# The gated residual sum of eight token tiles moved from VectorE to GpSimd

### What does this kernel compute?

```python
mix = jnp.concatenate([attn, sgu], axis=-1) @ p['w_o']
x = x + gate_a * _rms(mix, p['g_attn_post'])          # the sum in question
h = _rms(x, p['g_ffn_pre']) * (1.0 + scale_f) + shift_f
f = jnp.square(jax.nn.relu(h @ p['w_ff1'])) @ p['w_ff2']
x = x + gate_f * _rms(f, p['g_ffn_post'])
```

### Which lines change?

The residual sum of the tiles of S and P0 is made on GpSimd: one operation scales `otmp` by the reciprocal root, a second adds `x1`. The sums stand in LOADS between the transfers. P1 stays on VectorE with its one fused operation. A second part lets each half of a key bank be copied out by either engine (`Ke`, `Ko` in ON_ACT; before, the even head was always VectorE's and the odd head always ScalarE's). WORK, ON_ACT and LOADS are put in a new order throughout.

```diff
 LOADS = [
-    "m.2 bs m.1 m.3 lat.0 lat.1 uqr c ctx x.O m.6 v ones m.4 u m.5 m.7 x.P0 m.10 m.8 m.9 m.11 o x.P1 r.S r.P0.0 w2.0 w1.1 w1.0 r.P0.1 w2.1 w1.3 w1.2 w2.3",
-    "w1.4 w2.2 w1.5 w2.4 w2.5 w1.6 w1.7 w2.6 w2.7",
+    "m.2 bs m.1 m.3 lat.0 lat.1 c ctx uqr x.O v u ones m.6 m.4 m.5 x.P0 m.7 m.10 m.8 m.9 m.11 o x.P1 r.S fin.S.0 fin.S.1 fin.S.2 fin.S.3 r.P0.0 w2.0 w1.0",
+    "w1.1 fin.P0.0 w2.1 r.P0.1 fin.P0.1 w1.3 w1.2 w2.2 w1.5 fin.P0.2 w1.4 w2.3 w2.4 fin.P0.3 w2.5 w1.6 w1.7 w2.6 w2.7",
 ]
...
+    x1_pool = sig("x1_pool")
+    ON_POOL = ("S", "P0",)
+
+    def x1_at(g, t):
+        return (x1_pool if g in ON_POOL else x1_dve).at((g, t))
...
+    def key_on_act(g, h, c0):
+
+        return on_act("%s.%s.%d.%d" % ("Ko" if h % 2 else "Ke", g, h // 2, c0))
...
         def out_proj(g, t, half):
...
             if half == 0 and t >= 2:
-                dve.wait_ge(*x1_dve.at((g, t - 2)))
+                dve.wait_ge(*x1_at(g, t - 2))
...
                 if g != "S":
-                    dve.wait_ge(*x1_dve.at(({"P0": "S", "P1": "P0"}[g], 3)))
+                    dve.wait_ge(*x1_at({"P0": "S", "P1": "P0"}[g], 3))
...
     def pool_program(pool):
...
+        def finish(g, t):
+            sl, o = SLOT[g] + t, 40 + 4 * t
+            pool.wait_ge(*stats_act.at((("o", g, t), "rstd")))
+            pool.wait_ge(*x1_in[sl].at("x"))
+            pool.wait_ge(*o_bank(g, t, 1).out_dve.at(("o", g, t, 1)))
+            pool.tensor_scalar(out=otmp[t % 2][:, :], in0=otmp[t % 2][:, :], scalar1=stat[:, o + 3:o + 4], scalar2=None, op0=ALU.mult).then_inc(x1_pool.mark((g, t, "scaled")))
+            pool.wait_ge(*x1_pool.at((g, t, "scaled")))
+            pool.tensor_tensor(out=x1[sl][:, :], in0=otmp[t % 2][:, :], in1=x1[sl][:, :], op=ALU.add).then_inc(x1_pool.mark((g, t)))
...
         table = {"m": modulation, "lat": latents, "ctx": context, "v": gate_v, "u": gate_u, "c": combined, "uqr": rotated, "bs": bias_rows, "ones": ones, "x": inputs_of,
-                 "o": output_weights, "r": residual, "w1": first_weights, "w2": second_weights}
+                 "o": output_weights, "fin": finish, "r": residual, "w1": first_weights, "w2": second_weights}
```

More of the change, by code:

```diff
@@ L62 @@
 WORK = [
[23 rows of a table removed]
[23 rows of a table added]
 ]
 ON_ACT = """
-V.P0.0 V.P0.2 V.P0.3 V.P1.1 V.P1.3 V.S.0 V.S.1 V.S.3 V.S.5 V.S.9 aT.P0.0 aT.P0.1 aT.P0.2 aT.P0.3 aT.P1.1 aT.P1.3 aT.S.1 aT.S.2 cT.P0.1 cT.P1.0 cT.P1.1
-cT.S.0 h.O.0 h.O.5 h.O.6 h.P0.3 h.P0.6 lat.O.0 lat.O.1 lat.O.2 lat.O.3 lat.P0.1 lat.P0.3 lat.P1.0 lat.P1.2 q.P0.2 q.P0.3 q.P1.1 q.P1.2 q.P1.3 q.P1.4
-q.P1.5 q.S.0 q.S.2 q.S.4 q.S.6
+Ke.P1.2.0 Ke.S.2.768 Ko.P0.0.0 Ko.P0.1.0 Ko.P0.3.0 Ko.P1.1.0 Ko.P1.2.0 Ko.P1.3.0 Ko.S.0.512 Ko.S.0.768 Ko.S.1.0 Ko.S.1.512 Ko.S.2.0 Ko.S.2.512
+Ko.S.3.0 Ko.S.3.768 V.P0.1 V.P0.2 V.P0.3 V.P1.1 V.P1.3 V.S.1 V.S.3 V.S.5 aT.P0.0 aT.P0.1 aT.P0.2 aT.P1.0 aT.P1.1 aT.S.0 aT.S.2 cT.P0.1 cT.P1.0 cT.P1.1
+cT.S.0 h.O.0 h.O.5 h.P0.0 h.P0.2 lat.O.1 lat.O.2 lat.O.3 lat.P0.0 lat.P0.1 lat.P0.2 lat.P0.3 lat.P1.0 lat.P1.2 q.P0.2 q.P0.4 q.P0.7 q.P1.2 q.P1.4
+q.P1.5 q.P1.6 q.P1.7 q.S.0 q.S.3 q.S.4 q.S.5
 """.split()
 LOADS = [
-    "m.2 bs m.1 m.3 lat.0 lat.1 uqr c ctx x.O m.6 v ones m.4 u m.5 m.7 x.P0 m.10 m.8 m.9 m.11 o x.P1 r.S r.P0.0 w2.0 w1.1 w1.0 r.P0.1 w2.1 w1.3 w1.2 w2.3",
-    "w1.4 w2.2 w1.5 w2.4 w2.5 w1.6 w1.7 w2.6 w2.7",
+    "m.2 bs m.1 m.3 lat.0 lat.1 c ctx uqr x.O v u ones m.6 m.4 m.5 x.P0 m.7 m.10 m.8 m.9 m.11 o x.P1 r.S fin.S.0 fin.S.1 fin.S.2 fin.S.3 r.P0.0 w2.0 w1.0",
+    "w1.1 fin.P0.0 w2.1 r.P0.1 fin.P0.1 w1.3 w1.2 w2.2 w1.5 fin.P0.2 w1.4 w2.3 w2.4 fin.P0.3 w2.5 w1.6 w1.7 w2.6 w2.7",
 ]
@@ L744, in scores @@
                     kb = bank("K.%s.%d.%d" % (g, h // 2, c0))
-                    pe.wait_ge(*(kb.out_act if h % 2 else kb.out_dve).at(("K", g, h // 2, c0)))
+                    pe.wait_ge(*(kb.out_act if key_on_act(g, h, c0) else kb.out_dve).at(("K", g, h // 2, c0)))
             if i == 3:
@@ L748, in scores @@
                 kb = bank("K.S.%d.768" % (h // 2))
-                pe.wait_ge(*(kb.out_act if h % 2 else kb.out_dve).at(("K", "S", h // 2, 768)))
+                pe.wait_ge(*(kb.out_act if key_on_act("S", h, 768) else kb.out_dve).at(("K", "S", h // 2, 768)))
             if g == "S":
@@ L985, in keys @@
             m, b = width(c0), bank("K.%s.%d.%d" % (g, p, c0))
+            own = [i for i in range(2) if key_on_act(g, 2 * p + i, c0)]
+            if not own:
+                return
             act.wait_ge(*b.full.at(("K", g, p, c0)))
@@ L988, in keys @@
                 act.wait_ge(*S[S_LAST % 2].full.at(("s", S_LAST)) if p == 3 else S[P0_V_LAST % 2].full.at(("s", P0_V_LAST)))
-            act.activation(out=kT(g, 2 * p + 1, c0, m)[0:64, :], in_=b.ap[64:128, 0:m], func=AF.Copy).then_inc(b.out_act.mark(("K", g, p, c0)))
+            for i in own:
+                last = act.activation(out=kT(g, 2 * p + i, c0, m)[0:64, :], in_=b.ap[64 * i:64 * i + 64, 0:m], func=AF.Copy)
+            last.then_inc(b.out_act.mark(("K", g, p, c0)))
         def values(g, k):
@@ L1002, in gate_v @@
             if i == 0 and g == "P1":
-                act.wait_ge(*x1_dve.at(("S", 3)))
+                act.wait_ge(*x1_at("S", 3))
             act.activation(out=gv[:, i, :], in_=b.ap[:, 0:512], func=AF.Gelu_apprx_tanh).then_inc(b.out_act.mark(("v", g, i)))
@@ L1048, in prep_stats @@
                 if sg:
+                    if sg in (1, 2):
+                        act.wait_ge(*x1_at("S" if sg == 1 else "P0", 3))
                     if sg < 3:
@@ L1055, in prep_stats @@
                 else:
-                    act.wait_ge(*x1_dve.at(("S", i)))
+                    act.wait_ge(*x1_at("S", i))
                     act.wait_ge(*bank("q.P1.7").full.at(("q", "P1", 7)))
@@ L1452, in keys @@
             m, b = width(c0), bank("K.%s.%d.%d" % (g, p, c0))
+            own = [i for i in range(2) if not key_on_act(g, 2 * p + i, c0)]
+            if not own:
+                return
             dve.wait_ge(*b.full.at(("K", g, p, c0)))
@@ L1455, in keys @@
                 dve.wait_ge(*S[S_LAST % 2].full.at(("s", S_LAST)) if p == 3 else S[P0_V_LAST % 2].full.at(("s", P0_V_LAST)))
-            dve.tensor_copy(kT(g, 2 * p, c0, m)[0:64, :], b.ap[0:64, 0:m]).then_inc(b.out_dve.mark(("K", g, p, c0)))
+            for i in own:
+                last = dve.tensor_copy(kT(g, 2 * p + i, c0, m)[0:64, :], b.ap[64 * i:64 * i + 64, 0:m])
+            last.then_inc(b.out_dve.mark(("K", g, p, c0)))
         def values(g, k):
@@ L1539, in finish @@
         def finish(g, t):
+            if g in ON_POOL:
+                return
             sl, o = SLOT[g] + t, 40 + 4 * t
```

### What does the profiler show before the change?

The page is one execution under the profiler, slowest core; times in us unless marked ns, Lnnn a source line. Parts: engine busy times, 40 slices in busy tenths (PEclk is TensorE's granted clock), DMA queues, the critical chain, the costliest instruction groups (busy, mean ns, idle before and its releaser), DMA issues.

```text
span 616.7 us, 13367 instructions; the slowest of 8 cores (611.3 to 616.7 us)
## 1 busy us (share of the span) xinstructions
PE 570.6 (93%) x4306; PEld 352.1 (57%) x4306; DVE 314.5 (51%) x725; ACT 289.3 (47%) x626; POOL 38.7 (6%) x83
## 2 busy tenths in 40 slices
PE   3698799978999999899999999999999999999996
PEld 1443355645445545555766666666666666667762
DVE  4716847648598886745224332533353253316341
ACT  3336989837676578535413321432342233214231
POOL 8110010000110010100100000000000000000000
PEclk9998999789999999899999999999999999999999
DMA  7999994994885289899990400130011002001001
GB/s 174 170 172 235 168 173 150 126 141 101 139 289 97 48 188 201 149 163 171 172 171 22 99 3 0 69 36 1 1 70 36 1 34 71 0 1 70 1 2 68
DMA packets 28335, 61.46 MB, mean 100 GB/s; under 512 B 16865, under 2 KB 18157, under 8 KB 24174
## 3 DMA queue, kind: packets, MB, share of 16 engines
q0 software_dynamic: 9072, 48.32, 41.5%
q1 hardware_dynamic: 19198, 12.29, 8.5%
HBM read 86.23 MB, written 6.96 MB: 151 GB/s over the span
## 4 chain that ended last, share of the span: by engine, by line
PE 75%; DMA 9%; issue 5%; ACT 4%; DVE 4%; POOL 2%; SPq 1%; DVEq 0%; ACTq 0%; POOLq 0%
PE ps L831 26%; PE ps L852 22%; DMA w_lat_bf<-w_lat 5%; PE ps L805 5%; PE ps L865 4%; DMA xfP<-xp 3%; PE ps L611 3%; PE ps L703 2%; PE ps L711 2%; PE ps L753 2%; PE ps L647 1%; PE ps L776 1%; SPq L1806 1%; PE ps L757 1%; PE ps L552 1%
## 5 line engine op out<-in xcount | busy, mean ns | idle before, releaser
L831 PE MATMUL ps<-h2T,w 128*128 128x256 bf16 x1536 | 195.4, 273 | 2.1 <-ACT rl L1084 1.4
L831 PEld LDWEIGHTS ps<-h2T,w 128*128 128x128 bf16 x1536 | 149.1, 98 | 56.0 <-issue 3.6
L1084 ACT ACTIVATE rl<-ps 128x256 f32<-128x256 f32 x192 | 73.5, 384 | 190.9 <-PE ps L831 179.4
L852 PE MATMUL ps<-w,hid 128*128 128x512 bf16 x640 | 160.2, 379 | 1.3 <-DVE hid L1578 1.3
L1578 DVE TENSOR_TENSOR hid<-rl 128x256 bf16<-128x256 f32 x166 | 69.9, 424 | 136.8 <-ACT rl L1084 129.1
L852 PEld LDWEIGHTS ps<-w,hid 128*128 128x128 bf16 x640 | 62.2, 98 | 49.5 <-issue 1.5
L1023 ACT ACTIVATE PT<-ps 128x1024 bf16<-128x1024 f32 x56 | 55.8, 1020 | 7.0 <-PE ps L753 5.9
L805 PE MATMUL ps<-w_o_bf,catT 128*128 128x512 bf16 x192 | 44.7, 379 | 1.8 <-issue 1.3
L1104 ACT ACTIVATE junk<-ps 128x512 bf16<-128x512 f32 x24 | 14.4, 602 | 37.3 <-PE ps L852 23.9
L805 PEld LDWEIGHTS ps<-w_o_bf,catT 128*128 128x128 bf16 x192 | 18.3, 98 | 21.1 <-issue 2.8
L865 PE MATMUL ps<-w,kept 128*128 128x512 bf16 x104 | 26.2, 379 | 0.0
(11 more groups left out here) (290 smaller groups left out, 680.8 us busy)
## 6 DMA issues: line engine op xcount, KB each, us to landing
w<-w_ff POOLq DMA_DIRECT2D x16, 1024.0 KB, 16.6
wmB<-w_mod POOLq DMA_DIRECT2D x8, 1024.0 KB, 17.6
wmA<-w_mod POOLq DMA_DIRECT2D x4, 1024.0 KB, 21.0
xfP<-xp POOLq DMA_DIRECT2D x8, 512.0 KB, 18.3
xfS<-xs POOLq DMA_DIRECT2D x4, 512.0 KB, 8.7
xfO<-xs POOLq DMA_DIRECT2D x4, 512.0 KB, 41.1
w_o_bf<-w_o POOLq DMA_DIRECT2D x1, 2048.0 KB, 17.6
x<-xs POOLq DMA_DIRECT2D x4, 512.0 KB, 6.9
```

The costliest lines, as they stand in the source:

```text
L831: mm = pe.matmul(b.ap[:, 0:256], w1[fc // 4][:, kc, (fc % 4) * 128:(fc % 4 + 1) * 128], h2T[sg % 2][:, kc, :], start=kc == 0, stop=kc == 7)
L852: mm = pe.matmul(b.ap, hid[r][:, i * 128:(i + 1) * 128], w2[fc // 4][:, fc % 4, half * 512:(half + 1) * 512], start=fc == 0, stop=fc == 31)
L1084: act.activation(out=rl[fc % 2][:, :], in_=b.ap[:, 0:256], func=AF.Relu).then_inc(b.out_act.mark(("f1", sg, fc)))
```

### What were the times without the change?

| | |
|---|---|
| time, median of 3 runs | 619.37 us (618.71 to 620.87) |
| the profiled execution | 617.78 us, span of its slowest core 616.7 us |
| spans of the 8 cores | 611.3 to 616.7 us |
| TensorE busy | 570.6 us (93%) |
| VectorE busy | 314.5 us (51%) |
| ScalarE busy | 289.3 us (47%) |
| GpSimd busy | 38.7 us (6%) |

### What was expected?

TensorE was taken to bound 200 to 260 us, with feed-forward weight transfers as second limit behind it. 2.5 us gained minus 1 lost, given as about 1.4 us, made 618.0 us, range 612.5 to 623.5.

### Faster or slower?

Slower: a run takes 3.1% more time than it did.

| kernel | median | ratio to before | 95% interval |
|---|---|---|---|
| before | 619.42 us (618.71 to 620.87) | 1 | |
| changed | 639.32 us (636.71 to 639.85) | 1.031 | 1.0276 to 1.0343 |

The change costs 3.1%, some 19 us, against a forecast of 1.4 us gained. In some executions of any kernel the cores of one die show a lower granted clock and the time is some per cent longer; the ratios leave these out, a median counts all executions.

The account below looks back on a forecast made before the run.

Parts of the forecast that it names:

- What bounds the stretch: From 200 to 260 us TensorE is busy 56.13 of 60 us, so better feeding can give at most 3.9 us.
- expected gain of 2 to 3 us: TensorE idle time expected to go, mainly in 248 to 256 us, with 10.2 us of operations taken off VectorE.
- GpSimd takes 3.5 us a tile: Two GpSimd operations a tile: 1.2 us scaling plus 2.3 us sum, where VectorE took 1.28 us.
- The last P0 tile ends at about 269 us: Done on VectorE by 262.6 us, on GpSimd at about 269; the first P1 product waits, 1 us on TensorE.
- spreads the rest: The moved key copies and the new order were to spread the remaining work; no size given.
- Transfers may run dry for 2 us: GpSimd issues in order, so the weight block behind the first P0 tile starts late; transfers dry for some 2 us.
- The wait of 1.3 us in the kernel before: At 322.19 us TensorE idles 1.26 us before its second feed-forward product, as the last weight block arrives just then.
- The other side: GpSimd takes 5 us or more a tile or slows VectorE; P1 projection stalls, last weights 4 us later, 623.5 us.

### Why was the prediction wrong?

It forecast 618.0 us (612.5 to 623.5), a gain of 1.4 us from 2.5 won and 1 lost (which is 1.5); 639.32 us was measured, ratio 1.031 (1.0276 to 1.0343). The main cause is that GpSimd makes the sums: with all eight given back to VectorE, in the same new order, the ratio was 1.0132, so GpSimd accounts for 1.8 of the 3.1%. Its largest part is two sums that other engines need soon and that stand in GpSimd's list behind a transfer that waits. With the last two P0 sums on VectorE and the other six left on GpSimd the ratio was 1.0188, so these two cost 1.2%, about 7.5 us; and moving just these two in GpSimd's list, ahead of the weight transfer that waits for the end of attention, brought 1.031 down to 1.0219, 5.6 us. GpSimd's S sums cost 0.6%. The second cause is of like size: the new order with its key copies, 1.3% with the sums on VectorE and 1.1% with them all but left out.

- **What bounds the stretch: TensorE, with 3.9 us of idle time in 200 to 260 us.** Right. What could be won was small: when the eight sums in the new order reached over 1 column instead of 1,024, the ratio fell only from 1.0132 to 1.0112, 1.2 us, not told apart from nothing. So the expected gain of 2 to 3 us is not borne out even for a free helper, though the intervals do not exclude it; and the changed kernel still has 3.8 us of idle TensorE in the same 60 us.
- **GpSimd takes 3.5 us a tile.** Mis-sized: 5.2 us. The sum of two inputs was estimated well (2.3 us, measured 2.35); the scaling was put at 1.2 us by an operation that writes columns and reads none, and took 2.85 us. The Trainium skill, page "GPSIMD Engine Reference", section "4.1 Engine selection", calls one-input operations roughly line-rate and two-input ones about twice as slow as VectorE's; here the one-input scaling was the slower of the two, and the measurement decides.
- **The last P0 tile ends at about 269 us and costs TensorE 1 us.** This is the step that failed. It ended at 282.7 us, since the tile before it began at 270.36 us behind a transfer's wait, and three transfers stood between the two. VectorE idled 9.69 us for it and TensorE 5.24 us, and the next product ran 3.57 us for 1.89, with a granted clock of 0.83 in the 20 us from 280 us. The prediction named this wait but added up durations alone, and not when the queue would come to them: that is why it put 1 us where these two sums cost 7.5.
- **The new order "spreads the rest".** It was given no price, and that was the second error. With all eight sums on VectorE the new order and key copies ran at 1.0132, with sums of one column at 1.0112, 6.9 us over the kernel before. By the medians of the cores 2 to 3 us of it are lost by the S rows of the residual, at 173 to 175 us for 171.5, before any sum is made, and 1 to 2 us of these already when the output projection's weights are issued, at 151.6 and 152.9 us for 150.6. Which moved unit or key copy does it was not tried and stays open.
- **Transfers may run dry for 2 us.** The DMA share in 200 to 260 us fell from 0.73 to 0.52, more than expected, but to 0.65 already by the new order with the sums on VectorE. Its own price is small beside the stalls: on the slowest core TensorE waits 2.1 us once for a weight block, in place of 1.3. The wait of 1.3 us in the kernel before was read as one for the last block; the block that landed just ahead of its end, at 321.8 us, is the last but one, and the last landed at 326.7 us (344.1 us in the changed kernel).
- **The other side: 5 us a tile or a slowed VectorE, 623.5 us.** Both conditions came true and the time given was 16 us too low. Beside GpSimd's sum VectorE was stopped, not slowed: a one-column sum took 2.21 us for 0.15. Beside GpSimd's scaling it was stopped for part of the time: a scaling that takes VectorE 0.40 us took 0.40 to 1.20 us. The last weights landed 17 us later, where 4 were forecast. With the same GpSimd operations on a spare tile that nobody reads, and the real sums on VectorE, the ratio rose from 1.0132 to 1.0183, as much as with the S sums really on GpSimd (1.0188). So in the S part the blocked VectorE suffices as a cause; how much the wait for the finished sum adds there was not separated.

What stays open: the old order with the sums on GpSimd was not run, so what the move alone costs is known only in the new order. How each loss divides into idle time and a lower granted clock (0.973 over the run for 0.989) is open too.

### What carries over to other kernels?

An in-order queue that waits for buffers is a bad home for work whose result is needed soon: a sum there starts when the last wait ahead of it ends, and not when its inputs are ready, so work out that time before its length. Price a helper by an operation that reads what the real one reads, and count what it takes from its neighbour, whose operations can stand still until the helper's operation ends. And measure a new order by itself: here the order made to fit the move lost 1.1% even with the moved work left out.

### What did the runs show of the hardware?

- A GpSimd operation over 1,024 float32 columns took 2.85 us to scale one input by a column and 2.35 us to add two, 1.89 us to add a tile to itself; in the changed kernel the lengths hardly vary (2.84 to 2.88 and 2.34 to 2.36 us on the slowest core), in the kernel with the last two sums ahead in the queue one scaling took 3.01 us.
- While GpSimd adds two inputs, VectorE operations with two SBUF inputs or bf16 scalings from SBUF to SBUF wait for its end: 0.15 became 1.55 and 2.21 us, 0.41 became 1.97 us, while PSUM-reading ones beside them kept 0.69 us.
- While GpSimd scales one input (2.85 us), such VectorE operations wait for part of it: a bf16 scaling begun within 0.1 us of its start took 1.20 us, one begun 1.2 us in took 0.40, one begun 2.1 us in took 0.89 and ended 0.15 us behind GpSimd's.
